# A second projection unit in plain float32, its split halves made later

**Trace summary.** How to read it: one execution, slowest core, us unless ns; L and a number is a source line. 1 busy time by engine, 2 the same in 40 slices (tenths; PEclk the granted TensorE clock), 3 DMA queues, 4 the chain that set the end, 5 groups by cost and what they waited for, 6 DMA issues and landing times.

```text
span 621.8 us, 12071 instructions; the slowest of 8 cores (620.1 to 621.8 us)
## 1 busy us (share of the span) xinstructions
PE 611.7 (98%) x4014; PEld 571.7 (92%) x4014; DVE 358.3 (58%) x692; ACT 285.6 (46%) x534; POOL 130.7 (21%) x96
## 2 busy tenths in 40 slices
PE   8999999999999999999999999999999999999996
PEld 7898888888989999999999987789999999999995
DVE  3898765784238499999988885218300233334001
ACT  4754546655347677777767556243211211112111
POOL 3022211110005333343326565103001000000000
PEclk9999999999999999999999999999999999999999
DMA  8971761220727787788988875678668798899821
GB/s 243 331 247 38 180 227 70 67 72 1 220 68 193 201 264 220 229 220 222 278 265 223 223 212 173 193 210 266 204 207 259 219 299 268 261 264 271 263 75 40
DMA packets 37838, 124.15 MB, mean 200 GB/s; under 512 B 7089, under 2 KB 7489, under 8 KB 37762
## 3 DMA queue, kind: packets, MB, share of 16 engines
q1 hardware_dynamic: 37778, 123.38, 67.7%
HBM read 121.96 MB, written 1.40 MB: 198 GB/s over the span
## 4 chain that ended last, share of the span: by engine, by line
PE 86%; DVE 4%; DMA 3%; issue 3%; ACT 3%; DVEq 0%; SPq 0%; ACTq 0%
PE banks L575 20%; PE banks L601 19%; PE banks L647 12%; PE banks L576 10%; PE banks L949 7%; PE banks L775 6%; DMA xk<-xpk 2%; PE banks L892 2%; PE banks L897 2%; PE banks L723 2%; DMA wfr<-w 1%; DVE ev L1151 1%; ACT wh L1449 1%; PE banks L968 1%; PE banks L969 1%
## 5 line engine op out<-in xcount | busy, mean ns | idle before, releaser
L576 PE MATMUL banks<-h,wl 128*128 128x210 f32 (+1 forms) x352 | 91.3, 259 | 0.0
L575 PE MATMUL banks<-h,wh 128*128 128x420 f32 (+1 forms) x288 | 89.8, 374 | 0.0
L601 PE MATMUL banks<-hf,raw 128*128 128x146 f32 x608 | 77.1, 287 | 0.0
L601 PEld LDWEIGHTS banks<-hf,raw 128*128 128x128 f32 x608 | 76.3, 189 | 0.0
L576 PEld LDWEIGHTS banks<-h,wl 128*128 128x128 f32 x352 | 67.1, 191 | 0.2 <-issue 0.2
L575 PEld LDWEIGHTS banks<-h,wh 128*128 128x128 f32 x288 | 54.1, 188 | 2.4 <-issue 0.2
L1684 ACT ACTIVATE banks<-apad,vec_s 128x210 f32<-128x210 f32 (+1 forms) x44 | 22.1, 502 | 65.0 <-DVE apad L1039 64.6
L575 PE MATMUL banks<-h,whx 128*128 128x420 f32 x160 | 49.0, 369 | 0.0
L601 PE MATMUL banks<-hf,rawx 128*128 128x146 f32 x352 | 45.0, 287 | 0.0
L775 PE MATMUL banks<-wfh,xth 128*128 128x512 f32 x112 | 44.7, 399 | 0.0
L601 PEld LDWEIGHTS banks<-hf,rawx 128*128 128x128 f32 x352 | 44.4, 189 | 0.1
(11 more groups left out here) (259 smaller groups left out, 1351.0 us busy)
## 6 DMA issues: line engine op xcount, KB each, us to landing
raw<-w SPq DMA_DIRECT2D x136, 512.0 KB, 5.2
rawx<-w SPq DMA_DIRECT2D x64, 512.0 KB, 5.1
wfr<-w SPq DMA_DIRECT2D x8, 512.0 KB, 11.8
xt<-xpt SPq DMA_DIRECT2D x7, 512.0 KB, 5.8
xk<-xpk SPq DMA_DIRECT2D x7, 512.0 KB, 7.6
lng_s<-lng SPq DMA_DIRECT2D x2, 512.0 KB
lnb_s<-lnb SPq DMA_DIRECT2D x2, 512.0 KB
x<-xin SPq DMA_DIRECT2D x2, 452.0 KB, 6.8
```

What stands on the lines that cost most here:

```text
L575: pe.matmul(bank[:, 0:2 * T], hi, rhs, start=first, stop=skip, skip_group_check=skip)
L576: return pe.matmul(bank[:, 0:T], lo, rhs[:, 0, :], start=False, stop=last or skip, skip_group_check=skip)
L601: mm = pe.matmul(bank[:, 0:T1], raw_unit(u)[:, k * P:(k + 1) * P], src[:, k, :], start=k == 0, stop=k == KD - 1)
```

**Old kernel.**

| What | Value |
|---|---|
| median of 3 runs | 623.76 us (623.37 to 623.77) |
| the profiled execution's own time | 623.45 us |
| its span on the slowest core | 621.8 us |
| TensorE products, busy | 611.7 us (98%) |
| TensorE weight loads, busy | 571.7 us (92%) |
| VectorE busy | 358.3 us (58%) |
| ScalarE busy | 285.6 us (46%) |
| GpSimd busy | 130.7 us (21%) |
| TensorE in the chain that ended last | 86% |

**Task.**

```python
h = rms_norm(x, norm_mix[layer])
proj = jnp.einsum('btd,de->bte', h, w_in)          # w_in: 1024 x AB_IN
q, fz, i_in, g, p = proj[..., :o1], proj[..., o1:o2], proj[..., o2:o3], proj[..., o3:o4], proj[..., o4:]
log_f = jnp.logaddexp(jnp.log(lb), jnp.log1p(-lb) + jax.nn.log_sigmoid(fz))
k = (1.0 - lb) * jax.nn.sigmoid(-fz)
```

**Modification.** Forget unit 1 is multiplied in plain float32 for the core's own rows, as unit 0 is. `hs` grows from two to four feature blocks, so ScalarE makes two more plain copies. The product that opens the second half of each bank moves from feature block 2 to 4, the first of unit 2. The high and low halves of unit 1, still needed by the prefix products, are made after those of unit 0, ahead of the query units 8 to 11.

```diff
-SPLIT_ORDER = [*range(1, 8), 0, *range(8, U_ABO), *range(U_FI[0], SPLIT)]
+SPLIT_ORDER = [*range(2, 8), 0, 1, *range(8, U_ABO), *range(U_FI[0], SPLIT)]
...
-        hs = at("hs_f", [P, 2, T0], F32, wh_at + 3 * 4096)
+        hs = at("hs_f", [P, 4, T0], F32, wh_at + 3 * 4096)
...
-                def forget_plain():
-
-                    pe.wait_ge(wfi_loaded[0], 16)
+                def forget_plain(u):
+
+                    pe.wait_ge(wfi_loaded[u], 16)
                     for j in range(HEADS):
-                        for k in range(2):
+                        for k in (2 * u, 2 * u + 1):
                             if j == 0:
                                 pe.wait_ge(hs_ready, k + 1)
                             pe.matmul(ps[j][:, 0:T0], wfr[:, 0, k, j * P:(j + 1) * P], hs[:, k, :], start=k == 0, stop=True,
...
-                            if k == 2:
+                            if k == 4:
 
                                 for c, w, part in ((0, hi, 0), (T0, hi, 1), (0, lo, 0)):
...
-                forget_plain()
-                forget(1)
+                forget_plain(0)
+                forget_plain(1)
...
# VectorE
-                    if half == 0:
-                        low(1)
...
-                for u in (0, 8, 9, 10, 11):
+                for u in (0, 1, 8, 9, 10, 11):
                     low(u)
...
# ScalarE
-                for d in range(2):
+                for d in range(4):
                     act.activation(hs[:, d, :], x[:, d, S0:XC], ACT.Copy, scale=col(GAIN[0] + d)).then_inc(hs_ready, 1)
                 for d in range(4):
                     h_high(0, d)
-                high(1)
...
-                for u in (4, 5, 6, 7, 0, 8, 9, 10):
+                for u in (4, 5, 6, 7, 0, 1, 8, 9, 10):
                     high(u)
```

**Estimate beforehand.** The prediction took TensorE to bound the kernel where the change acts: 0.50 us of added work plus 0.3 us of new wait is 0.8 us, 0.6 us after a later wait returns part, so 624.4 us, range 623.6 to 625.2 us.

**Outcome.** Run time stayed within half a per cent, up by 0.19%.

The changed kernel takes 624.77 us (median of 15 runs) against 623.77 us for the kernel before (15 runs): a ratio of 1.0019 with a 95% interval of 1.0011 to 1.0027. It is slower, by about a fifth of a per cent. The prediction was 624.4 us, with 623.6 to 625.2 us as the range. A few executions of either kernel took 20 to 100 us longer, with a lower granted clock on the cores of one die; the ratios and mean spans given here leave them out.

The account below looks back on a forecast made before the run.

Parts of the forecast that it names:

- TensorE's own sum of plus 0.50 us: TensorE's instruction stream at the start: 0.38 us for the plain second unit plus 0.12 us for unit 2.
- 0.38 us for the second plain unit: Second forget unit on TensorE: 2.99 us when plain instead of 2.61 us when split, so plus 0.38 us.
- The extra 0.12 us for unit 2: Unit 2 on TensorE: products opening each bank's second half move there, at 0.34 instead of 0.31 us per feature block.
- The new wait: TensorE at the column unit starting at 34.26 us: VectorE's difference ends near 35.1 us, TensorE comes at 34.76, about 0.3 us.
- The sum to this point: TensorE's added work and its wait at the first query unit together: 0.50 + 0.3 = 0.8 us.
- The part given back later: A later wait for the prefix loads may return a part of the 0.8 us, so that 0.6 us remain.
- VectorE's backlog as a cost of its own: VectorE's backlog of 1.2 us is never worked off before the recurrence and comes on top in full.
- strongest way to the other side: VectorE's backlog before the recurrence paid in full: 0.50 + 1.2 = 1.7 us, 625.5 us, slower by 0.27%; slower had chance 0.15.
- over a microsecond of slack: VectorE's differences after that of the first query unit: each has over a microsecond to spare, so no further wait.
- What was said of the start: Near 12 us TensorE had the second unit's halves just as it got to them, so removing that work gains nothing.

**Why the prediction was right about the outcome and wrong in its terms.**

**The main cause.** The change moves one VectorE difference of 1.21 us (the low half of forget unit 1) from about 12 us, where VectorE had time, to about 30 us, where its differences stand in a row and TensorE waits for the one behind it. The first query product starts 12.1 us after the first value product instead of 11.2 us, 0.9 us later as a mean of eight cores (1.2 and 1.3 us in two repeats). The span of a core rose by 0.9 us as a mean, in both repeats. Two runs show that this is the cause. One dead difference of that size, put at that place into the kernel before, made the slowest core 1.3 us later (625.01 against 623.69 us) and the mean core 1.0 us. The changed kernel with that difference, and ScalarE's copy ahead of it, moved into VectorE's gap near 15 to 19 us took 623.67 us, against 623.52 us for the kernel before and 624.57 us for the changed one beside it. A third run shows that the wait at the first query product is only the first place at which the late difference can be paid: with the halves of three query units made ahead of the two forget units', the 11.2 us came back on every core, and the mean core was still 0.87 us later than before.

**TensorE's own sum of plus 0.50 us was mis-sized; it is about 0.05 us.** The 0.50 us were 0.38 us for the second plain unit and 0.12 us for the products that open the second half of a bank. From the first norm product to the first value product core 5, the slowest core before, takes 14.72 us before (8.35 to 23.07) and 14.77 us after (7.89 to 22.66); as a mean it is 14.83 us on the eight cores before and 14.88 us on 23 cores in three profiles of the changed kernel, its one core with a bad start left out. The prediction read the first plain unit as 2.99 us, from its start to the start of the second unit (10.51 to 13.50 us). That stretch held a wait. The two plain units of the changed kernel together take 5.69 us (9.91 to 15.60), 2.85 us each: 0.24 us more than the split unit's 2.61 us. The other 0.14 us of the 2.99 us were a wait for VectorE's half of unit 1. With the wait gone, the two units together cost 0.09 us more on this core. The extra 0.12 us for unit 2 was right (0.10 us: 7.06 against 6.96 us from the second group of norm products to the value products). And the first four norm products with their squares became 0.14 us shorter (2.02 against 2.16 us), since GpSimd's four squares took 2.12 instead of 2.27 us; VectorE's first differences of `h`, which ran beside them before, now start later.

The Trainium skill, "FP8 and Floating Point Precision", section "TensorE Precision Notes", gives a true float32 product four passes through the array; by that, 210 columns are 840, an estimate of 0.35 us at 2.4 GHz. The trace agrees, with 5.69 us / 16 = 0.356 us for one product, at a granted clock of 1.00.

**The new wait was forecast at the right instruction and with the wrong size.** The prediction had the low half of the first query unit end near 35.1 us, on a core whose first norm product starts at 8.35 us, 26.75 us later; on the same core of the changed kernel it ends 26.75 us after it (7.89 to 34.64), and the product starts at 34.78 us. So VectorE's end was estimated well. But TensorE was forecast to come 0.5 us late, and it comes 0.05 us late, so nearly all of the delay shows as a wait: 0.93 us there instead of 0.3 us (from 33.85 us, 11.19 us after the first value product, to 34.78 us; the trace lists 0.78 us of it as idle time). The sum to this point was 0.8 us forecast and 0.98 us measured on that core: two misses, and that they offset each other was luck.

**The part given back later was guessed, not read.** The prediction took off 0.2 us for a wait for the prefix loads. That wait exists, as one of TensorE for the prefix keys: it stood on four of eight cores before (0.8 us each) and on one or two of eight in three profiles of the changed kernel, and the prefix stage is 0.3 to 0.5 us shorter as a mean of the cores. The time is that of the slowest core, though, and it rose by 1.00, 0.89 and 1.05 us in three comparisons, more than the 0.6 us forecast, and even the mean core became 0.9 us later. A core that had no such wait has nothing to give back.

**VectorE's backlog as a cost of its own.** The forecast's strongest way to the other side put the backlog on top in full, for 625.5 us. That did not happen, but it named a real thing: the backlog is not worked off on the way to the prefix stage, and it is paid once, mainly at the first place where TensorE meets it. When the wait at the first query product alone was spared, by making only that unit's halves ahead of the forget units', the last pool half still came 0.8 us late and the fourth prefix chunk 1.05 us late, and every core waited for the prefix keys. The slowest core then lost 0.5 us (624.00 against 623.50 us), but the mean core 0.86 us, as much as in the changed kernel. The two waits are alternatives: TensorE, held up at the query unit, is no longer early at the prefix loads. The prediction held that later low halves have over a microsecond of slack. That holds for the changed kernel in so far as no core of it waits at the second query unit; with the first unit's halves made ahead, one core did, for 0.41 us. But the prediction did not look past the query units.

**What was said of the start does not hold.** The prediction held that TensorE had the halves of unit 1 just as it got to them, so that nothing is gained by taking that work away at 12 us. It was waiting for them. On every core of the kernel before the first product of the split second unit starts 0.26 us after the end of VectorE's difference for it, and the first plain unit ahead of it seems to take 2.98 to 3.49 us instead of 2.85 us. VectorE's difference on core 5 before, which ends 0.26 us ahead of the 13.50 us at which the second unit starts there, and TensorE on core 7, whose wait is the longest:

```profile
12.02 1.22 DVE L991 TENSOR_TENSOR wfl<-wfr,wfh 128x1024 fp32r<-128x1024 f32 x1 [1.13 <-ACT wfh L1439]
```

```profile
12.46 0.45 PE L698 MATMUL banks<-h,wfh 128*128 128x210 f32 x2 [0.48 <-DVE wfl L991]
```

These waits are gone, and that pays for the plain unit: the first two units took 5.82 us before and 5.70 us after, as a mean of the cores. Some cores now wait for unit 2 instead (0.82 us on the core that shows most).

**What to carry to other kernels.**

Work taken from an engine early and put back later is priced at the place where it comes back: look there for how full that engine is, who waits for the instructions in its row, and what that chain releases further on, stores and loads included. When a wait is removed and the time does not follow, measure the same landmarks on every core, and the mean span of all cores beside the slowest one, since the delay may only have moved to the next place where the same late engine is needed. And before a duration is taken from the distance between two starts, look whether the second one waited on any core.

**What was not expected of the hardware.**

The clock of TensorE fell at the start on single cores. On core 7 of the changed kernel's profiled execution the input landed late (GpSimd's squares, which wait for it, start at 8.68 us, against 5.93 to 7.64 us on the others), and TensorE stood idle for 2.05 us between its warm-up products and the first norm product at 9.38 us. The windows of that core (us, sum and busy time of TensorE, granted clock, DMA share, GB/s):

```profile
6.00:8.00 2.00, 1.34 (x10) 1.00 0.94 255
8.00:10.00 2.00, 0.62 (x3) 0.97 1.05 337
10.00:12.00 2.00, 2.00 (x7) 0.50 0.96 328
12.00:14.00 2.00, 2.00 (x9) 0.68 1.01 332
```

From 10 to 12 us the granted clock is 0.50, the level of 1.2 GHz, and the first value product starts at 25.54 us, against 21.83 to 23.12 us on the seven other cores. That core sets the 624.1 us of the page. One core of the run with the query units first did the same, after 2.29 us of idle time. Whether the change makes such starts more frequent is not shown, and one count speaks against it. Core 7 has a granted clock of 0.995 over its whole execution. A clock of 0.996 or less stands on 12 of 288 cores of the changed kernel's executions and on 19 of 448 of those of the kernel before, 4% of either; how many of them fell at the start is not on record. The dead difference gave the whole loss with the start of the kernel before.
